# Late stage of a diffusion-backbone layer: gate products of two groups placed ahead of their merges, another PSUM pair order, and VectorE steps and transposes in other places

## The chip, the cores and the metric

One Trainium2 chip, 8 cores, all running the same program on their own share of the data, with no exchange between them. The metric is the device time in microseconds of the slowest core. TensorE (PE in rows) multiplies into PSUM, eight banks of 128 x 512 f32; VectorE (DVE) and ScalarE (ACT) empty these banks; GpSimd (POOL) works on SBUF and issues nearly all loads; SyncE (SP) issues a few loads and the stores. Each engine runs its own list in order and waits on semaphores where a step needs another engine's result. A group of matmuls that accumulate into a bank may start only when the readers of the bank's last contents have finished.

## What is computed

One layer, for 1024 context tokens and 512 latent tokens per core (with halos). The part that the change touches is the end of the mixer and the start of the feed-forward part:

```
def _merge(pool_out, na_out, gp, gn, w_pool_proj, w_na_proj, w_o):
    a = pool_out @ w_pool_proj
    b = na_out @ w_na_proj
    return (jax.nn.sigmoid(gp) * a + jax.nn.sigmoid(gn) * b) @ w_o
...
    x = x + ga * _merge(pool, na, gp, gn, w_pool_proj, w_na_proj, w_o)
    h = _modulated_norm(x, norm_ffn_g, sf, cf)
    x = x + gf * _conv_ffn(h, w_up, conv_w, conv_b, w_down)
```

`gp` and `gn` are the gates, columns of the input projection. `_modulated_norm` is an RMS norm with a scale and a shift. `_conv_ffn` is an up projection, a width-3 convolution over positions, `silu(a) * g`, and a down projection.

## The kernel before

Each engine has a function that walks the same lists of steps (plans), so a plan sets the order on all five engines at once. Five plans follow one another: keys and values, queries and context attention, latent attention with the context part of the merge (`_sample_plan`), the late stage (`_late_plan`), and the feed-forward part (`_ffn_plan`).

**End of `_sample_plan`.** The context merge runs beside the latent attention. Its last group is (7, 1): gate products MB and MD (TensorE L756, tanh on ScalarE L980), branch products MA and MC (L769), then on VectorE two scalings (tanh + 1) x product into `sb_th` (L1058) and their sum into `sb_mergedT_p` (L1050). VectorE also has the four steps DV of the last attention head pair: a copy out of PSUM (L1237), two reciprocals (L1245), and two products into `sb_naT_s` (L1050). These steps signal `O.na`, on which the first latent branch product SC waits, and the halo load on SyncE.

**`_late_plan`.** For each of 8 channel blocks oc of the latent tokens: SB and SD are gate products (L808, 16 matmuls of 257 columns each), tanh on ScalarE (L1019) into `sb_th2a` (even oc) or `sb_th2b` (odd oc); SA and SC are branch products (L819, 8 matmuls each), scaled on VectorE, and after SC the sum goes to `sb_mergedT_s`. The scaling of SA waits for the tanh of SB, that of SC for the tanh of SD. Among them stand, for token tiles k of 128: WO k, the output projection (L782, 2 x 8 matmuls of 512 columns, scaled by VectorE into one of three `sb_otmp`, added to the residual on GpSimd, L473); NQ k, sum of squares on ScalarE (L985); NR, the reciprocal root for four tiles, Ln and Exp on ScalarE (L873, L875) with a table load ahead of it and one ahead of the next tanh; NX k, scaling of a tile on VectorE into `sb_xh` (L1054); T2 (g, i), 8 transposes of four tiles (L793), emptied by ScalarE for even i (L997) and VectorE for odd i (L1055). The first T2 of a group needs the four NX of the group. WO 12 projects the two halo tokens and needs the sum of oc = 7.

**PSUM.** `Turns` hands out banks in a fixed rotation per name. The latent products of `_late_plan` take pairs from `trip`; the context products, then WO, take single banks 0 to 3 from `main`; attention scores used (4, 5); T2 uses 6 and 7. `take` makes TensorE wait for whatever last emptied the banks it gives, by whichever name they were taken.

**`_ffn_plan`.** F (h, t): up projection of channel block h for token part t, `a` and `g` halves of 8 matmuls (L845; L849 for the latent part t = 2), ScalarE L1042 and two VectorE steps L1058 for each half (the convolution, into `sb_tab`), silu on ScalarE (L1023), product on GpSimd (L514). T2 (2, i) transposes the latent tiles; TH transposes the halo tokens (L827) and has three small VectorE steps. F (0, 2) is the first that needs TH and all T2 (2, i). ROW are two products for the output gate (L562).

Of the kernel before, what the change touches and what calls it, by code (L numbers as in the profile page):

```python
# [13 lines left out]
D = 1024  # L14
# [128 lines left out]
def _sample_plan(chain):  # L143

    def pieces(m, oc, t):
        return [("P" + m, (oc, t, i)) for i in range(0, 6 if m in "BD" else 2, 2)] + [("M" + m, (oc, t))]

    dense = []  # L150
# [12 lines left out]
    total = 0.94 * sum(COST[d[0]] for d in dense)
    out, spent, av, div = [], 0, 0, []
    for i, s in enumerate(steps):
        out.append(("AS", s))
        out += chain[:2]
        chain = chain[2:]
        while dense and spent < total * (i + 1) / len(steps):
            spent += COST[dense[0][0]]  # L170
            out.append(dense.pop(0))

        while av <= i - (2 if steps[av][2] else 3):
            out.append(("AV", steps[av]))
# [12 lines left out]

def _late_plan():


    S = lambda oc, names: [("S" + n, oc) for n in names]
    NX = lambda *ks: [("NX", k) for k in ks]
    R = lambda a, b: [("NR", (a, b))]
    out = S(0, "BDAC") + S(1, "BD") + [("U", "g10")] + S(1, "AC") + [("WO", 0), ("WO", 1)] + [("U", "res%d" % t) for t in range(4, 8)] + [("NQ", 0), ("WO", 2), ("NQ", 1), ("WO", 3), ("NQ", 2)]
    out += S(2, "BD") + [("NQ", 3)] + R(0, 3) + NX(0) + S(2, "A") + NX(1) + S(2, "C") + NX(2) + S(3, "BD") + NX(3) + [("U", "g11"), ("T2", (0, 0)), ("T2", (0, 1))] + S(3, "AC") + [("U", "pn1"), ("T2", (0, 2)), ("WO", 4), ("T2", (0, 3)), ("WO", 5)]
    out += S(4, "BD") + [("NQ", 4), ("WO", 6), ("NQ", 5)] + S(4, "AC") + [("WO", 7), ("NQ", 6)] + S(5, "BD") + [("U", "up0"), ("NQ", 7)] + R(4, 7) + [("U", "res%d" % t) for t in range(8, 12)] + S(5, "A") + NX(4) + S(5, "C") + NX(5)
    out += S(6, "BD") + NX(6) + S(6, "A") + NX(7) + S(6, "C") + [("T2", (1, 0))] + S(7, "BD") + [("T2", (1, 1))] + S(7, "AC") + [("T2", (1, i)) for i in (2, 3)] + [("U", "up1"), ("WO", 12), ("U", "up2"), ("WO", 8), ("NQ", 12)] + R(12, 12) + NX(12)
    for k in range(8, 12):
        out += ([("WO", k + 1)] if k < 11 else []) + [("NQ", k)] + R(k, k) + NX(k)
    return out  # L200


def _ffn_plan():

    out = [("F", (0, 0)), ("F", (0, 1)), ("TH", 0), ("F", (1, 0)), ("T2", (2, 0)), ("T2", (2, 1)), ("F", (1, 1)), ("T2", (2, 2)), ("T2", (2, 3)),
           ("F", (2, 0)), ("F", (0, 2)), ("F", (1, 2)), ("ROW", 0), ("ROW", 1), ("F", (2, 1)), ("F", (2, 2))]
    return out + [("F", (h, t)) for h in range(3, 22) for t in range(3)]


def _write_program(known):  # L210
# [18 lines left out]
    def sb(name, shape, dt, off):  # L229
        return nc.alloc_sbuf_tensor_at("sb_" + name, shape, dt, offset=off)  # L230
# [16 lines left out]
    R = [sb("ring%d" % i, [128, 8, 512], BF16, R0_ + 8192 * i) for i in range(NRING)]  # L247
# [30 lines left out]
    T1, T2 = sb("T1", [128, 1088], F32, W + 58720), sb("T2", [128, 1088], F32, W + 63072)  # L278
# [1254 lines left out]
```

## Time and profile before

| | us |
|---|---|
| median of 3 runs (lowest, highest) | 813.01 (811.39, 813.94) |
| the profiled execution, its own time | 813.03 |
| its span, slowest core (core 3) | 811.5 |
| spans of the other seven cores | 806.3 to 810.9 |
| TensorE busy, share of the span | 736.8, 91% |
| VectorE busy | 472.7, 58% |
| ScalarE busy | 362.1, 45% |
| GpSimd busy | 224.7, 28% |

The span runs from the first to the last instruction of the core. Times in rows are counted from the span's start. A matmul's row ends later than the moment at which TensorE can start the next group, since matmuls overlap; what counts for TensorE's pace is the distance between starts. The end of the latent attention is at 354 us, the late stage runs to 455 us, the feed-forward part from there to the end.

### The profile page before, as it was taken

The numbers are of one execution on the slowest core, as the hardware profiler recorded it, in microseconds if no ns is written. First come the engines' busy times: TensorE is split into PE (matmuls) and PEld (weight loads), VectorE is DVE, ScalarE is ACT, GpSimd is POOL, SyncE is SP. The second block draws the span as 40 slices with busy tenths as digits, with TensorE's granted clock in tenths as the row PEclk, the third lists the DMA queues.
The fourth block names the chain that finished last, engine by engine and source line by source line (L and its number), as shares of the span: only waits on it lengthen the run. The fifth ranks groups of instructions, "written<-read, shape, count | busy, mean of one in ns | idle before, by whom it ended". The sixth has DMA issues, their size and how long they took to land.

```text
span 811.5 us, 14345 instructions; the slowest of 8 cores (806.3 to 811.5 us)
## 1 busy us (share of the span) xinstructions
PE 736.8 (91%) x4740; PEld 419.6 (52%) x4740; DVE 472.7 (58%) x716; ACT 362.1 (45%) x620; POOL 224.7 (28%) x248
## 2 busy tenths in 40 slices
PE   0566999988789999999898989999999999999997
PEld 0333555555445555565575455666555555544443
DVE  3155563478736656553535689888888888311112
ACT  3165455875464445422453655655665655100000
POOL 4124402500100010016242533344433344233320
PEclk9968999998899999999999999999999999999999
DMA  9999552498595875239629624722222222213111
GB/s 187 167 258 258 162 102 52 70 101 141 86 165 100 152 117 96 47 73 235 148 35 217 124 55 81 128 53 53 53 53 53 53 40 53 52 52 104 65 65 65
DMA packets 31146, 84.65 MB, mean 104 GB/s; under 512 B 7010, under 2 KB 16610, under 8 KB 25444
## 3 DMA queue, kind: packets, MB, share of 16 engines
q0 software_dynamic: 18432, 70.85, 46.8%
q1 hardware_dynamic: 12644, 12.89, 5.0%
q8 instruction: 41, 0.67, 0.3%
q14 instruction: 29, 0.24, 0.1%
HBM read 128.89 MB, written 10.49 MB: 172 GB/s over the span
## 4 chain that ended last, share of the span: by engine, by line
PE 78%; issue 5%; DMA 5%; DVE 5%; ACT 5%; POOL 2%; DVEq 0%; ACTq 0%; POOLq 0%
PE ps L845 17%; PE ps L864 14%; PE ps L849 9%; PE ps L756 6%; DMA sb_xin_b<-xp 5%; PE ps L782 4%; PE ps L769 3%; PE ps L808 3%; PE ps L645 2%; PE ps L720 2%; PE ps L623 2%; PE ps L634 2%; PE ps L735 2%; PE ps L609 2%; PE ps L699 2%
## 5 line engine op out<-in xcount | busy, mean ns | idle before, releaser
L1058 DVE SCALAR_TENSOR_TENSOR sb_tab<-ps,sb_cvec,sb_tab 128x510 f32<-128x510 f32 (+1 forms) x264 | 196.5, 749 | 30.6 <-ACT sb_tab L1042 12.1
L845 PE MATMUL ps<-sb_hT_p,sb_ring 128*128 128x512 bf16 x704 | 155.9, 379 | 0.3 <-DVE sb_tab L1058 0.3
L1042 ACT ACTIVATE sb_tab<-ps,sb_cvec 128x512 f32<-128x512 f32 x132 | 102.6, 779 | 94.3 <-PE ps L845 61.3
L514 POOL TENSOR_TENSOR sb_actT<-sb_tab 128x512 bf16<-128x512 f32 x66 | 83.9, 1271 | 147.8 <-ACT sb_tab L1023 147.8
L864 PE MATMUL ps<-sb_ring,sb_actT 128*128 128x512 bf16 x528 | 114.1, 379 | 0.0
L845 PEld LDWEIGHTS ps<-sb_hT_p,sb_ring 128*128 128x128 bf16 x704 | 68.6, 98 | 78.9 <-issue 0.8
L864 PEld LDWEIGHTS ps<-sb_ring,sb_actT 128*128 128x128 bf16 x528 | 51.7, 98 | 62.1
L849 PE MATMUL ps<-sb_hT_s,sb_ring 128*128 128x258 bf16 x704 | 81.0, 273 | 1.0 <-DVE sb_tab L1058 1.0
L849 PEld LDWEIGHTS ps<-sb_hT_s,sb_ring 128*128 128x128 bf16 x704 | 68.3, 97 | 14.7 <-issue 1.3
L1050 DVE TENSOR_TENSOR sb_ybuf<-ps,sb_GF 128x512 f32<-128x512 f32 x24 | 16.6, 692 | 93.3 <-PE ps L864 93.3
L966 ACT ACTIVATE sb_PT<-ps 128x514 bf16<-128x514 f32 (+1 forms) x72 | 44.3, 616 | 56.4 <-PE ps L720 55.8
L756 PE MATMUL ps<-sb_hT_p,sb_ring 128*128 128x512 bf16 x256 | 65.5, 385 | 0.8 <-ACT sb_pooled_p L971 0.8
L1058 DVE SCALAR_TENSOR_TENSOR sb_th<-sb_th,ps 128x512 f32<-128x512 f32 x32 | 21.8, 684 | 39.6 <-PE ps L769 39.4
L1023 ACT ACTIVATE sb_tab<-sb_tab 128x512 f32<-128x512 f32 x66 | 40.8, 620 | 0.0
L756 PEld LDWEIGHTS ps<-sb_hT_p,sb_ring 128*128 128x128 bf16 x256 | 25.1, 99 | 21.9 <-issue 2.2
L534 POOL TENSOR_TENSOR sb_ybuf<-sb_ybuf,sb_xres_p 128x512 f32<-128x512 f32 x16 | 20.3, 1268 | 53.4 <-DVE sb_ybuf L1050 53.1
L808 PE MATMUL ps<-sb_hT_s,sb_ring 128*128 128x257 bf16 x256 | 29.7, 274 | 3.6 <-DVE sb_th2a L1058 1.8
L1058 DVE SCALAR_TENSOR_TENSOR sb_otmp<-ps,sb_GA 128x512 f32<-128x512 f32 (+1 forms) x26 | 17.9, 689 | 25.2 <-PE ps L782 24.6
L720 PE MATMUL ps<-sb_Q_s,sb_KT_s 128*128 128x257 bf16 (+3 forms) x168 | 28.8, 264 | 0.8 <-ACT sb_PT L966 0.8
L782 PE MATMUL ps<-sb_ring,sb_mergedT_p 128*128 128x512 bf16 x128 | 28.4, 379 | 0.9 <-DVE sb_th2b L1058 0.9
L553 PE MATMUL ps<-sb_scb,sb_ring 128*128 128x2 bf16 x256 | 7.7, 164 | 23.6 <-DMA sb_ring<-w_mod 22.2
L808 PEld LDWEIGHTS ps<-sb_hT_s,sb_ring 128*128 128x128 bf16 x256 | 25.0, 98 | 8.0 <-issue 4.3
(190 smaller groups left out, 1034.1 us busy)
## 6 DMA issues: line engine op xcount, KB each, us to landing
sb_ring<-w_mod POOLq DMA_DIRECT2D x12, 1024.0 KB, 12.0
sb_ring<-w_in POOLq DMA_DIRECT2D x11, 1024.0 KB, 16.5
sb_ring<-w_up POOLq DMA_DIRECT2D x11, 1024.0 KB, 10.0
sb_ring<-w_pn POOLq DMA_DIRECT2D x4, 1024.0 KB, 11.5
sb_xres_p<-xp POOLq DMA_DIRECT2D x8, 512.0 KB, 10.9
sb_ring<-w_down POOLq DMA_DIRECT2D x4, 1024.0 KB, 8.1
yp<-sb_ybuf SPq DMA_DIRECT2D x16, 256.0 KB, 2.0
sb_EB<-eb POOLq DMA_DIRECT2D x4, 708.0 KB, 12.3
```

Source lines behind the costliest of these rows:

```text
L514: e.tensor_tensor(out=dst, in0=tab[:, s, 0, :], in1=tab[:, s, 1, :], op=ALU.mult).then_inc(*inc("act.T", k))
L720: i = e.matmul(ps[:, b + o, p0:p0 + n], lhsT=KT_s[:, j, kc0:kc0 + 128], rhs=qs(o, j)[:, t * 257 + q0:t * 257 + q0 + n], start=ctx, stop=Tr ...
L756: i = e.matmul(ps[:, b, :], lhsT=r[:, kc, o0:o0 + 128], rhs=hT_p[:, kc, t * 512:(t + 1) * 512], start=kc == 0, stop=kc == 7)
L782: i = e.matmul(ps[0:m, b, :], lhsT=lhs[:, kc, :], rhs=r[:, kc, :], start=kc == 0, stop=kc == 7)
L808: i = e.matmul(ps[:, b + t, 0:257], lhsT=r[:, kc, o0:o0 + 128], rhs=hT_s[:, kc, 383 + t * 257:640 + t * 257], start=kc == 0, stop=kc == 7)
L845: i = e.matmul(ps[:, b, :], lhsT=r[:, kc, o0:o0 + 128], rhs=hT_p[:, kc, t * 512:(t + 1) * 512], start=kc == 0, stop=kc == 7)
L849: i = e.matmul(ps[:, b + q, 0:258], lhsT=r[:, kc, o0:o0 + 128], rhs=hT2_s[:, kc, q * 256:q * 256 + 258], start=kc == 0, stop=kc == 7)
L864: i = e.matmul(ps[:, bs[oi], :], lhsT=actT[:, k, c0:c0 + 128], rhs=r[:, kk, :], start=k == 0, stop=k == 21)
L966: e.activation(out=PT4[:, n % 4, :].rearrange("p (o c) -> p o c", o=2)[:, :, 0:w], in_=ps[:, b:b + 2, 0:w], func=AF.Exp).then_inc(*inc("AS ...
L1023: e.activation(out=tab[:, s, 0, :], in_=tab[:, s, 0, :], func=AF.Silu).then_inc(*inc("cv.silu", k))
L1042: e.activation(out=dst, in_=src, func=AF.Identity, scale=cvc[:, ch, 1:2], bias=cvc[:, ch, 3:4]).then_inc(*inc("cv.%s0" % nm, k))
L1058: return e.scalar_tensor_tensor(out=out, in0=a, scalar=s, in1=b, op0=op0, op1=op1)
```

## The change

Only orders change; each engine runs the same instructions on the same shapes as before. Four places:

1. `_sample_plan`: the four last DV steps stand behind all that is left of the context merge, where they stood among it.
2. `_late_plan`: SB, SD of oc = 0 and of oc = 1 come first, then SA, SC of both. The T2 and NX steps stand in other places: the scalings of SA 2 and SC 2 and of SA 5 and SC 5 come ahead of NR and NX; the first T2 of group 0 comes behind SC 3, one T2 stands between the two halves of WO 4 and 5 and behind them; those of group 1 stand between SB 7, SD 7 and SA 7.
3. `trip` rotates as (4, 5), (2, 3), (0, 1), where it rotated as (0, 1), (2, 3), (4, 5).
4. `_ffn_plan`: T2 (2, 0) takes TH's place, two T2 follow F (1, 0), one follows F (1, 1), and TH stands behind that.

```
@@ _sample_plan
     div = [("DV", (3, 1, n)) for n in range(4)]
-    while dense or div:
-        out += dense[:3] + div[:1]
-        dense, div = dense[3:], div[1:]
+    out += dense + div
@@ _late_plan
-    out = S(0, "BDAC") + S(1, "BD") + [("U", "g10")] + S(1, "AC") + [("WO", 0), ("WO", 1)] + [("U", "res%d" % t) for t in range(4, 8)] + [("NQ", 0), ("WO", 2), ("NQ", 1), ("WO", 3), ("NQ", 2)]
-    out += S(2, "BD") + [("NQ", 3)] + R(0, 3) + NX(0) + S(2, "A") + NX(1) + S(2, "C") + NX(2) + S(3, "BD") + NX(3) + [("U", "g11"), ("T2", (0, 0)), ("T2", (0, 1))] + S(3, "AC") + [("U", "pn1"), ("T2", (0, 2)), ("WO", 4), ("T2", (0, 3)), ("WO", 5)]
-    out += S(4, "BD") + [("NQ", 4), ("WO", 6), ("NQ", 5)] + S(4, "AC") + [("WO", 7), ("NQ", 6)] + S(5, "BD") + [("U", "up0"), ("NQ", 7)] + R(4, 7) + [("U", "res%d" % t) for t in range(8, 12)] + S(5, "A") + NX(4) + S(5, "C") + NX(5)
-    out += S(6, "BD") + NX(6) + S(6, "A") + NX(7) + S(6, "C") + [("T2", (1, 0))] + S(7, "BD") + [("T2", (1, 1))] + S(7, "AC") + [("T2", (1, i)) for i in (2, 3)] + [("U", "up1"), ("WO", 12), ("U", "up2"), ("WO", 8), ("NQ", 12)] + R(12, 12) + NX(12)
+    out = S(0, "BD") + S(1, "BD") + [("U", "g10")] + S(0, "AC") + S(1, "AC") + [("WO", 0), ("WO", 1)] + [("U", "res%d" % t) for t in range(4, 8)] + [("NQ", 0), ("WO", 2), ("NQ", 1), ("WO", 3), ("NQ", 2)]
+    out += S(2, "BD") + [("NQ", 3)] + S(2, "AC") + R(0, 3) + NX(0) + S(3, "B") + NX(1) + S(3, "D") + [("U", "g11")] + NX(2) + S(3, "A") + NX(3) + S(3, "C") + [("U", "pn1"), ("T2", (0, 0)), ("T2", (0, 1)), ("WO", 4), ("T2", (0, 2)), ("WO", 5), ("T2", (0, 3))]
+    out += S(4, "BD") + [("NQ", 4), ("WO", 6), ("NQ", 5)] + S(4, "AC") + [("WO", 7), ("NQ", 6)] + S(5, "BD") + [("U", "up0"), ("NQ", 7)] + [("U", "res%d" % t) for t in range(8, 12)] + S(5, "AC") + R(4, 7) + NX(4)
+    out += S(6, "B") + NX(5) + S(6, "D") + NX(6) + S(6, "A") + NX(7) + S(6, "C") + [("T2", (1, 0))] + S(7, "B") + [("T2", (1, 1))] + S(7, "D") + [("T2", (1, 2))] + S(7, "AC") + [("T2", (1, 3)), ("U", "up1"), ("WO", 12), ("U", "up2"), ("WO", 8), ("NQ", 12)] + R(12, 12) + NX(12)
@@ _ffn_plan
-    out = [("F", (0, 0)), ("F", (0, 1)), ("TH", 0), ("F", (1, 0)), ("T2", (2, 0)), ("T2", (2, 1)), ("F", (1, 1)), ("T2", (2, 2)), ("T2", (2, 3)),
+    out = [("F", (0, 0)), ("F", (0, 1)), ("T2", (2, 0)), ("F", (1, 0)), ("T2", (2, 1)), ("T2", (2, 2)), ("F", (1, 1)), ("T2", (2, 3)), ("TH", 0),
@@ _write_program
-                  main=one(0, 1, 2, 3), pair=[(0, 1), (2, 3)], trip=[(0, 1), (2, 3), (4, 5)],
+                  main=one(0, 1, 2, 3), pair=[(0, 1), (2, 3)], trip=[(4, 5), (2, 3), (0, 1)],
```

VectorE at the end of the latent attention, before. `sb_th` rows are the scalings of context merge group (7, 1), `sb_naT_s` rows the last DV products, `sb_th2a` rows the scalings of SA 0 and SC 0:

```order
L1237 COPY sb_raw<-ps 128x514
L1245 RECIPROCAL sb_rc<-sb_raw 64x257 x2
L1050 TENSOR_TENSOR sb_naT_s<-sb_raw,sb_rc 64x257
L1058 SCALAR_TENSOR_TENSOR sb_th<-sb_th,ps 128x512 x2
L1050 TENSOR_TENSOR sb_mergedT_p<-sb_th 128x512
L1050 TENSOR_TENSOR sb_naT_s<-sb_raw,sb_rc 64x257
L1058 SCALAR_TENSOR_TENSOR sb_th2a<-sb_th2a,ps 128x514 x2
```

VectorE at the same place, after (lines are numbered two lower in the changed file):

```order
L1235 COPY sb_raw<-ps 128x514
L1056 SCALAR_TENSOR_TENSOR sb_th<-sb_th,ps 128x512 x2
L1048 TENSOR_TENSOR sb_mergedT_p<-sb_th 128x512
L1243 RECIPROCAL sb_rc<-sb_raw 64x257 x2
L1048 TENSOR_TENSOR sb_naT_s<-sb_raw,sb_rc 64x257 x2
L1056 SCALAR_TENSOR_TENSOR sb_th2a<-sb_th2a,ps 128x514 x2
```

The two scalings and the sum moved from behind the reciprocals to ahead of them.

VectorE at NX 0 to 3 (`sb_xh` rows) and the scalings of oc = 2 (`sb_th2a`) and oc = 3 (`sb_th2b`), before:

```order
L1054 TENSOR_SCALAR sb_xh_110<-sb_xres_p,sb_st_n 128x1024
L1058 SCALAR_TENSOR_TENSOR sb_th2a<-sb_th2a,ps 128x514
L1054 TENSOR_SCALAR sb_xh_110<-sb_xres_p,sb_st_n 128x1024
L1058 SCALAR_TENSOR_TENSOR sb_th2a<-sb_th2a,ps 128x514
L1050 TENSOR_TENSOR sb_mergedT_s<-sb_th2a 128x514
L1054 TENSOR_SCALAR sb_xh_110<-sb_xres_p,sb_st_n 128x1024 x2
```

And after:

```order
L1056 SCALAR_TENSOR_TENSOR sb_th2a<-sb_th2a,ps 128x514 x2
L1048 TENSOR_TENSOR sb_mergedT_s<-sb_th2a 128x514
L1052 TENSOR_SCALAR sb_xh_110<-sb_xres_p,sb_st_n 128x1024 x3
L1056 SCALAR_TENSOR_TENSOR sb_th2b<-sb_th2b,ps 128x514
L1052 TENSOR_SCALAR sb_xh_110<-sb_xres_p,sb_st_n 128x1024
```

The scalings of oc = 2 no longer stand behind NX 0 and NX 1; NX 3 now stands behind the scaling of SA 3.

TensorE at the head of the feed-forward part, before (L845 are F (h, 0) and F (h, 1), L827 is TH, L793 are T2 (2, i)):

```order
L845 MATMUL ps<-sb_hT_p,sb_ring_61 128x512 x32
L827 MATMUL ps<-sb_identB,sb_xhh 128x2 x8
L845 MATMUL ps<-sb_hT_p,sb_ring_61 128x512 x16
L793 MATMUL ps<-sb_identB,sb_xh_110 128x128 x16
L845 MATMUL ps<-sb_hT_p,sb_ring_61 128x512 x16
```

And after:

```order
L843 MATMUL ps<-sb_hT_p,sb_ring_61 128x512 x32
L791 MATMUL ps<-sb_identB,sb_xh_110 128x128 x8
L843 MATMUL ps<-sb_hT_p,sb_ring_61 128x512 x16
L791 MATMUL ps<-sb_identB,sb_xh_110 128x128 x16
L843 MATMUL ps<-sb_hT_p,sb_ring_61 128x512 x16
L791 MATMUL ps<-sb_identB,sb_xh_110 128x128 x8
L825 MATMUL ps<-sb_identB,sb_xhh 128x2 x8
```

TH moved from the first place to the last, with three small VectorE steps behind it. On GpSimd and SyncE the order of instructions is the same in both.

## Rows read from the trace of the kernel before

**Rows 1.** Stretches: length, busy of PE, PEld, DVE, ACT, POOL, PEclk, DMA, GB/s.
```profile
354.30:500.00 145.70, 135.13 (x945) 85.76 (x945) 85.38 (x130) 63.60 (x103) 56.26 (x58) 1.00 0.61 129
500.00:700.00 200.00, 200.00 (x1226) 119.44 (x1225) 169.20 (x227) 116.83 (x169) 80.06 (x70) 1.00 0.34 60
```

**Rows 2.** Waits, TensorE, 350 to 500 us: total, times, longest.
```profile
PE ps L793 <- DVE sb_xh L1054: 2.2, 3, 1.0
```

**Rows 3.** Timeline, last context merge: start, us, engine, line, [idle before <-releaser].
```profile
350.76 3.55 DVE L1245 RECIPROCAL sb_rc<-sb_raw 64x257 f32<-64x257 f32 x2
...
353.29 1.03 PE L769 MATMUL ps<-sb_naT_p,sb_ring 128*128 128x512 bf16 x4
354.34 0.42 DVE L1050 TENSOR_TENSOR sb_naT_s<-sb_raw,sb_rc 64x257 bf16<-64x257 f32 x1
354.69 1.27 DVE L1058 SCALAR_TENSOR_TENSOR sb_th<-sb_th,ps 128x512 f32<-128x512 f32 x2
...
356.10 3.69 PE L808 MATMUL ps<-sb_hT_s,sb_ring 128*128 128x257 bf16 x32 [1.78 <-DVE sb_th L1058]
```

**Rows 4.** Timeline, SC 1 and the start of WO 0.
```profile
365.82 1.04 PE L819 MATMUL ps<-sb_naT_s,sb_ring 128*128 128x257 bf16 x8
...
366.97 0.69 DVE L1058 SCALAR_TENSOR_TENSOR sb_th2b<-sb_th2b,ps 128x514 f32<-128x514 f32 x1 [0.19 <-PE ps L819]
...
367.81 13.97 PE L782 MATMUL ps<-sb_ring,sb_mergedT_p 128*128 128x512 bf16 x64 [0.94 <-DVE sb_th2b L1058]
```

**Rows 5.** Timeline, end of WO 3, then SB 2, SD 2 and SA 2.
```profile
381.62 3.70 PE L808 MATMUL ps<-sb_hT_s,sb_ring 128*128 128x257 bf16 x32
...
381.95 0.69 DVE L1058 SCALAR_TENSOR_TENSOR sb_otmp<-ps,sb_GA 128x512 f32<-128x512 f32 x1 [1.04 <-PE ps L782]
...
385.15 1.05 PE L819 MATMUL ps<-sb_pooled_s,sb_ring 128*128 128x257 bf16 x8
```

**Rows 6.** Timeline, SB 3, NX 0, tanh of SB 3, SD 3.
```profile
386.92 1.93 PE L808 MATMUL ps<-sb_hT_s,sb_ring 128*128 128x257 bf16 x16
...
389.17 0.75 DVE L1054 TENSOR_SCALAR sb_xh<-sb_xres_p,sb_st_n 128x1024 bf16<-128x1024 f32 x1 [6.53 <-ACT sb_st_n L875]
...
390.38 0.60 ACT L1019 ACTIVATE sb_th2b<-ps 128x514 f32<-128x514 f32 x1
...
390.67 1.93 PE L808 MATMUL ps<-sb_hT_s,sb_ring 128*128 128x257 bf16 x16 [1.82 <-DVE sb_th2a L1058]
```

**Rows 7.** Timeline, T2 (1, 0): three transposes, then five.
```profile
427.66 0.58 PE L793 MATMUL ps<-sb_identB,sb_xh 128*128 128x128 bf16 x3
...
429.29 0.44 PE L793 MATMUL ps<-sb_identB,sb_xh 128*128 128x128 bf16 x5 [1.04 <-DVE sb_xh L1054]
```

**Rows 8.** Timeline, sum of oc = 7 and the start of WO 12.
```profile
436.38 0.70 DVE L1050 TENSOR_TENSOR sb_mergedT_s<-sb_th2b 128x514 bf16<-128x514 f32 x1
...
437.44 2.75 PE L782 MATMUL ps<-sb_ring,sb_mergedT_s 128*2 128x512 bf16 x12 [1.06 <-DVE sb_mergedT_s L1050]
```

**Rows 9.** Timeline, head of the feed-forward part: T2 (2, 1), its emptying, F (1, 2).
```profile
460.74 6.14 DVE L1058 SCALAR_TENSOR_TENSOR sb_tab<-ps,sb_cvec,sb_tab 128x510 f32<-128x510 f32 x8
...
467.70 0.61 PE L793 MATMUL ps<-sb_identB,sb_xh 128*128 128x128 bf16 x8 [1.13 <-DVE sb_hT_s L1050]
...
470.48 0.99 DVE L1055 TENSOR_SCALAR sb_hT_s<-ps,sb_G2F,sb_modF 128x512 bf16<-128x512 bf16 x2
...
480.65 3.68 PE L849 MATMUL ps<-sb_hT_s,sb_ring 128*128 128x258 bf16 x32 [1.03 <-DVE sb_tab L1058]
```

**Rows 10.** Output projection weights: GpSimd's issue, then us from issue to landing.
```profile
354.86 0.53 POOL L351 DMA_DIRECT2D sb_ring<-w_o  x1 [31.89 <-PE ps L769]
sb_ring<-w_o POOLq DMA_DIRECT2D x1, 1024.0 KB, 10.4
```

**Rows 11.** Stretches, a wait of TensorE ahead of the stage, and what followed.
```profile
192.00:196.00 4.00, 1.31 (x12) 0.81 (x11) 3.68 (x8) 1.95 (x4) 0.00 (x0) 0.91 1.08 153
196.00:200.00 4.00, 4.00 (x35) 2.50 (x34) 3.07 (x3) 0.87 (x2) 0.00 (x0) 0.66 0.92 174
```

## The prediction

> **What bounds the kernel now.** I read the page's busy shares first: TensorE is busy 91% of the span, no other engine above 58%. Then the stretches [rows 1]: from 500 to 700 us TensorE is busy all of the time, so whatever the stage ahead of it gains or loses arrives at the end one for one; from 354.3 to 500 us it lacks 10.6 us in 145.7, and this is the only part that the change touches. Third, who ends TensorE's waits there: VectorE ends every one of them, none is ended by a DMA. The sum is therefore a list of TensorE's waits before and after. The other seven cores show the same list at the same distances.
>
> How a wait is priced. 64 matmuls of 512 columns take 381.62 - 367.81 = 13.81 us from start to start, 0.216 each [rows 4, 5]; 32 of 257 columns take 3.53, 0.110 each [rows 5]. So SB or SD takes 1.77, SA or SC 0.88, half a WO 1.73, F (h, 0) or a whole WO 3.45. A transpose moves a quarter of 512 columns: 0.054, 0.43 for eight, an estimate from the same rows. A printed wait is about 0.17 less than TensorE really loses, because the last matmul's row includes its tail: MC (7, 1) starts at 353.29, four matmuls need 0.86, the next group could start at 354.15 and starts at 356.10, so it loses 1.95 where 1.78 is printed [rows 3]. VectorE starts a scaling 0.33 after a 512-column group could be followed (381.95 against 381.62) [rows 5] and 0.27 after a 257-column one (366.97 against 366.70); it takes 0.69, and TensorE starts 0.14 behind its end [rows 4].
>
> **The change, part by part**, in order of time, each as TensorE's loss before and after.
>
> (a) SB 0. Before it takes banks (0, 1), which MA and MC (7, 1) hold until VectorE has scaled them, behind 3.55 us of reciprocals and a product: loss 1.95 [rows 3]. Now it takes (4, 5), free since the last attention exp, long before. SD 0 takes (2, 3), which hold the gates of (7, 1) and are emptied by tanh alone, and SB 1 takes (0, 1): it starts at 354.15 + 3.53 = 357.7, and with the reciprocals behind, both scalings end at about 353.29 + 0.86 + 0.33 + 0.69 = 355.2. Loss 0: gain 1.95. The price is that `sb_naT_s` comes later: sum until 356.0, reciprocals 3.55, two products 0.42 each, so 360.5 instead of 357.2. SC 0 needs it, but stands behind four gate products and SA 0, at 354.15 + 7.06 + 0.88 = 362.1. Cover 1.6 us. On SyncE the halo load waits for it too, 3.3 us later; the tile is used some 80 us on.
>
> (b) WO 0. Its bank (2, 3) is held by SC 1 in both orders, 8th use in a rotation of three. Before, TensorE could follow at 366.70 and starts at 367.81: loss 1.11 [rows 4]. Now four branch products run without gates between them, 0.88 apart, and VectorE owes two scalings and a sum for each pair. Counted from the first scaling: second at 0.88 (product), sum at 1.67, third at about 2.35, fourth at 2.97 where the product alone would allow 2.65. Loss 1.11 + 0.3 = 1.4: cost 0.3, between 0.2 and 0.45.
>
> (c) SB 2. With the new rotation it takes (0, 1), which WO 3 has just filled, where before it took (4, 5). WO 3's second half is scaled at 381.95 + 0.69 = 382.64, TensorE would start at 382.78, and did start at 381.62 [rows 5]: a new loss of 1.16, certain by the bank lists.
>
> (d) SD 3. Before it waits for the scaling of SA 2, which stands behind NX 0 and with it behind the whole root: it could start at 386.92 + 1.77 = 388.69 and starts at 390.67 [rows 6], loss 1.99. Now both scalings of oc = 2 stand ahead of NX 0: gain 1.99. What is late next is tanh of SB 3 behind the table load, which SC 3's pair needs: NX 0 and tanh keep their distance of 1.2 [rows 6] and move with SD 2 by -0.49 (1.95 - 0.3 - 1.16), so it ends at 390.98 - 0.49 = 390.5 and lets TensorE go at 390.63. SC 3 comes 9.72 (four gate and three branch products) behind SB 2 at 381.13, so at 390.85. No wait, by 0.2 us.
>
> (e) T2 (0, 0). Before, two waits for NX rows, 2.2 in all three minus the 1.04 of group 1 [rows 2, 7], with tails 1.45. Now TensorE reaches it at 391.73 and does three transposes until 391.9; NX 3 stands behind the scaling of SA 3 (391.1 to 391.8), takes about 0.7 and ends at 392.5, TensorE goes on at 392.64: loss 0.75, gain 0.7.
>
> (f) SB 5 has the fate of SB 2: (0, 1) straight behind WO 7: cost 1.16. SC 4 waits 0.3 for WO 6 in both.
>
> (g) T2 (1, 0). Before, three transposes at 427.66 and five at 429.29 [rows 7]: eight could be done by 428.1 and are by 429.58, loss 1.48, and SA 6 ahead of it loses about 0.2 behind a scaling that waits for the root. Now, as in (e), one wait of 0.75: gain 0.96.
>
> (h) WO 12 waits for the sum of oc = 7. Before: sum from 436.38 to 437.08, start 437.44, possible at 436.22: loss 1.22 [rows 8]. Two T2 stood between SC 7 and it, now one: 0.43 less cover: cost 0.45.
>
> Late stage: -1.95 + 0.3 + 1.16 - 1.99 - 0.7 + 1.16 - 0.96 + 0.45 = -2.5.
>
> (i) Head of the feed-forward part. Before, T2 (2, 1) loses 1.3 (1.13 printed) because TH's three small steps stand on VectorE behind eight convolution steps [rows 9]. Now T2 takes banks 6 and 7 without TH: this is gone. In a frame where F (0, 0) starts as before: T2 (2, 3) needs the bank of T2 (2, 1), whose emptying (0.99) stands behind four more convolution steps (6.14 / 8 = 0.77 each): eight steps from 460.74 end at 466.9, four more at 470.0, emptying at 470.95, TensorE 471.1, which it reaches at 470.3: 0.8 lost. Then F (0, 2) needs TH, which now follows four further convolution steps and the emptying of T2 (2, 3): VectorE 471 + 3.1 + 1.0 + 0.75 = 475.8, against 475.94 before. TensorE arrives some 0.5 earlier (1.3 + 0.05 - 0.8) and waits. F (1, 2) waits for the convolution of F (0, 2) as before (1.03 printed) [rows 9]. So what was won at T2 (2, 1) is lost again at the next two places: between -0.4 and +0.3, I take -0.1, since VectorE's chain, which sets F (0, 2) and F (1, 2), does the same work. ScalarE empties T2 (2, 0) 1.4 us ahead of the first step of F (1, 0); VectorE is busy until then anyway.
>
> Loads. GpSimd's list is the same; the gate image behind SD 1 is issued 4 us earlier, behind the residual tiles in the queue, so it delays none. The output weights are issued at 354.86 and land 10.4 later, at 365.3 [rows 10]; WO 0 wants them at 366.1 to 366.3 now. Cover about 0.9 us, where it was 2.5.
>
> **Sum.** -2.5 - 0.1 = -2.6 in a span of 811.5: 808.9. The execution's own time is 813.03, 1.5 above its span and equal to the median of 813.01. I round the gain to 2.5, since two covers of 0.2 and 0.9 us can only take from it: **810.5 us**. A measurement of this kernel can tell about 0.3% (2.4 us) from no change, so the forecast lies on that bound.
>
> **Rivals.**
> 1. The gain is eaten on its way: VectorE's backlog at (b) is 0.5 more, tanh of SB 3 and SB 6 come too late for SC 3 and SC 6 (covers 0.2, price 0.3 each), the head costs 0.3. For it: all these steps are chains of VectorE and ScalarE with nearly no slack. That leaves -1.2: 811.8.
> 2. The head gives what it promises: T2 (2, 3) and F (0, 2) don't wait as computed (0.8 + 0.4), or NX 3 and NX 7 come sooner: -3.8: 809.2. Against it: VectorE has no idle time there before [rows 9].
> 3. Slower: TensorE's clock falls. Ahead of this stage TensorE was busy 1.31 of 4 us, after a wait for VectorE, and in the next 4 us the granted clock was 0.66 on average, between its levels of 2.4 and 1.2 GHz [rows 11]: 0.34 x 4 = 1.4 us, with the 0.91 ahead 1.7. Three such falls cost 5.1 and end 2.6 us above before, at 815.6; from two on the change is slower. For it: the new order puts waits of 1.2 to 1.6 where there were none, at SB 2 and SB 5. Against it: between 354.3 and 500 us the clock was 1.00 with waits of up to 1.99 [rows 1, 6], and the longest now is about 1.7.
> The Trainium skill has a rule for this, in "TensorE: Matmul & The Clock Gate", section "A second HAM failure mode: psum-queue depth-cycling": short idle times between groups that cycle through PSUM banks can make the clock go back and forth. By that rule the old order should have lost clock here as well; the trace disagrees, with 1.00 over all of these waits. By the rule the time would be rival 3's 815.6; I weigh it by the trace.
> 4. The output weights land late: one us later than before and WO 0 waits 0.1 to 0.3; it needs 3.5 us to cancel the gain. The queue is nearly full there. Part of rival 1.
> 5. The change does not do what it says: excluded for the order, which was read engine by engine, and for the banks, which follow from it.
>
> **Chances.** Forecast, gain of 1.7 to 3.3: 0.72. Rival 1 with 4: 0.14. Rival 2: 0.07. Rival 3: 0.07. The forecast's own range is divided by the bound of 2.4 nearly in half, so: faster by over 0.3% 0.38 + 0.07 = 0.45, within 0.3% 0.34 + 0.14 = 0.48, slower 0.07. The range leaves out the slow end and a little of the fast one: 809.0 to 812.5.
>
> **What would show it.** In the profile after: no wait ahead of SB 0; WO 0 at a printed 1.2 to 1.3; new printed waits of 1.0 for VectorE's `sb_otmp` ahead of SB 2 and SB 5; none at SD 3; one wait of 0.6 in the first T2 of groups 0 and 1; 1.5 ahead of WO 12, which starts 2.5 us earlier than before against MC (7, 1); at the head no wait at T2 (2, 1), 0.6 at T2 (2, 3), 0.2 to 0.5 at F (0, 2), 1 at F (1, 2); PEclk 1.00 from 354 us on; TensorE full from 500 us on. The prediction is wrong if the output weights end WO 0's wait, if the clock falls in this stage, or if the stage gains 2.5 us and the end does not.

## The result and the profile after

| | before | after |
|---|---|---|
| median of 20 runs, us | 812.62 | 810.64 |
| the profiled execution, its own time | 813.03 | 809.77 |
| its span (core 3) | 811.5 | 808.2 |
| TensorE busy, share of the span | 91% | 91% |

The ratio of the times is 0.9975, with a 95% interval of 0.9967 to 0.9983: 2.0 us less, between 1.4 and 2.7. The whole interval lies below 1, so the gain is real, though it is smaller than the 0.3% (2.4 us) that the prediction took for the least that a measurement can tell. The median is 0.1 us from the forecast of 810.5. (Runs in which one group of four cores ran at a lower clock are left out of the ratio.)

In the profile the gain is easier to see than in the times. The cores reach the end of the latent attention at different moments, from 348.7 to 353.9 us before the change, and the slowest sets the time. From there on they march alike. So I use one **distance** for each core: from the start of the last matmul of MC (7, 1) to the start of the last matmul of the down projection. The view of one line's instructions gives both; here core 0 after, first and last start at the end of each row:

```profile
L767 PE MATMUL ps<-sb_naT_p,sb_ring x64: 376/379/380, 216.6 to 350.6; 128*128 128x512 bf16 x64
L862 PE MATMUL ps<-sb_ring,sb_actT x528: 379/379/379, 687.0 to 800.7; 128*128 128x512 bf16 x176
```

That is 800.7 - 350.6 = 450.1. Over the eight cores it is 452.7 to 452.8 before and 449.8 to 450.1 after: every core gains 2.6 to 3.0 us, 2.7 in the middle. The times' interval just reaches this value. Why the times show 0.7 less isn't shown: the single executions of one kernel lie over 3 us apart, and what the distance leaves out is the part ahead of MC (7, 1), where the cores differ by up to 5 us from one another.

TensorE's timeline after, core 3, from the end of the latent attention (start, us, engine, line, operation, [idle before <- releaser]; lines are two lower than before: L806 gates, L817 branches, L780 WO, L791 T2, L843 and L847 F):

```profile
352.90 1.03 PE L767 MATMUL ps<-sb_naT_p,sb_ring 128*128 128x512 bf16 x4
353.77 7.23 PE L806 MATMUL ps<-sb_hT_s,sb_ring 128*128 128x257 bf16 x64
...
365.71 13.97 PE L780 MATMUL ps<-sb_ring,sb_mergedT_p 128*128 128x512 bf16 x64 [1.18 <-DVE sb_th2b L1056]
380.70 3.69 PE L806 MATMUL ps<-sb_hT_s,sb_ring 128*128 128x257 bf16 x32 [1.01 <-DVE sb_otmp L1056]
...
392.18 0.89 PE L791 MATMUL ps<-sb_identB,sb_xh 128*128 128x128 bf16 x13 [0.56 <-DVE sb_xh L1052]
...
400.71 3.70 PE L806 MATMUL ps<-sb_hT_s,sb_ring 128*128 128x257 bf16 x32
...
414.38 3.69 PE L806 MATMUL ps<-sb_hT_s,sb_ring 128*128 128x257 bf16 x32 [1.01 <-DVE sb_otmp L1056]
...
425.87 0.44 PE L791 MATMUL ps<-sb_identB,sb_xh 128*128 128x128 bf16 x5 [0.56 <-DVE sb_xh L1052]
...
434.46 17.53 PE L780 MATMUL ps<-sb_ring,sb_mergedT_s 128*2 128x512 bf16 x80 [1.51 <-DVE sb_mergedT_s L1048]
```

Four waits of [rows 2, 3, 6, 7] are gone or shorter (SB 0, SD 3, the first T2 of either group), and four stand where none or a shorter one stood (SB 2 and SB 5, WO 0 with 1.18 for 0.94, WO 12 with 1.51 for 1.06). 353.77 is SB 0, 0.87 behind MC (7, 1), with all four gate products in one row: no wait at SB 0 nor at SB 1. 380.70 is SB 2 and 414.38 SB 5, each with the new wait for VectorE's scaling of the WO tile ahead (`sb_otmp`). There is no row with a wait at SD 3, where 1.82 was printed [rows 6]. Of before, two starts are needed beside those of [rows 3 to 8], SB 4 and SB 5:

```profile
404.35 3.70 PE L808 MATMUL ps<-sb_hT_s,sb_ring 128*128 128x257 bf16 x32
416.85 3.70 PE L808 MATMUL ps<-sb_hT_s,sb_ring 128*128 128x257 bf16 x32
```

The head of the feed-forward part after, same core:

```profile
459.51 3.61 PE L843 MATMUL ps<-sb_hT_p,sb_ring 128*128 128x512 bf16 x16 [0.17 <-DVE sb_tab L1056]
...
467.99 0.61 PE L791 MATMUL ps<-sb_identB,sb_xh 128*128 128x128 bf16 x8 [0.52 <-DVE sb_hT_s L1053]
...
472.69 3.68 PE L847 MATMUL ps<-sb_hT_s,sb_ring 128*128 128x258 bf16 x32 [0.25 <-DVE sb_hT_s L1048]
477.39 3.68 PE L847 MATMUL ps<-sb_hT_s,sb_ring 128*128 128x258 bf16 x32 [1.03 <-DVE sb_tab L1056]
```

The 1.13 at T2 (2, 1) [rows 9] became 0.52 at T2 (2, 3) and 0.25 at F (0, 2), which needs TH. And the stretches that answer to [rows 1]:

```profile
354.00:500.00 146.00, 138.09 (x966) 87.53 (x964) 91.49 (x135) 65.10 (x106) 58.25 (x60) 1.00 0.63 131
500.00:700.00 200.00, 200.00 (x1220) 118.77 (x1218) 166.21 (x222) 114.56 (x167) 77.79 (x67) 1.00 0.35 62
```

TensorE lacks 7.9 us of this stretch, where it lacked 10.6; behind 500 us it is full and the clock is 1.00 in both.

### The profile page after: what moved, and what is told of

Read it like the earlier page. It is cut to its first block, busy times and chain, and to the rows that moved or that the text cites. A ratio compares the mean times of both kernels' runs of the same rounds, so it can differ in the third digit from the quotient of the medians.

```text
span 808.2 us, 14345 instructions; the slowest of 8 cores (803.8 to 808.2 us)
## 1 busy us (share of the span) xinstructions
PE 736.5 (91%) x4740; PEld 419.6 (52%) x4740; DVE 473.2 (59%) x716; ACT 361.1 (45%) x620; POOL 224.4 (28%) x248
## 4 chain that ended last, share of the span: by engine, by line
PE 79%; issue 5%; DVE 5%; DMA 4%; ACT 4%; POOL 1%; DVEq 0%; ACTq 0%; POOLq 0%
PE ps L843 17%; PE ps L862 14%; PE ps L847 9%; PE ps L754 7%; DMA sb_ring<-w_mod 4%; PE ps L780 4%; PE ps L806 4%; PE ps L767 3%; PE ps L643 2%; PE ps L718 2%; PE ps L733 2%; PE ps L621 2%; PE ps L632 2%; PE ps L607 2%; PE ps L697 2%
## 5 line engine op out<-in xcount | busy, mean ns | idle before, releaser
L843 PE MATMUL ps<-sb_hT_p,sb_ring 128*128 128x512 bf16 x704 | 155.9, 379 | 0.2 <-DVE sb_tab L1056 0.2
L843 PEld LDWEIGHTS ps<-sb_hT_p,sb_ring 128*128 128x128 bf16 x704 | 68.6, 98 | 78.9 <-issue 0.7
L847 PE MATMUL ps<-sb_hT_s,sb_ring 128*128 128x258 bf16 x704 | 81.0, 273 | 1.3 <-DVE sb_tab L1056 1.0
L847 PEld LDWEIGHTS ps<-sb_hT_s,sb_ring 128*128 128x128 bf16 x704 | 68.3, 97 | 15.2 <-issue 2.0
L806 PE MATMUL ps<-sb_hT_s,sb_ring 128*128 128x257 bf16 x256 | 29.6, 274 | 2.0 <-DVE sb_otmp L1056 2.0
L780 PE MATMUL ps<-sb_ring,sb_mergedT_p 128*128 128x512 bf16 x128 | 28.4, 379 | 1.2 <-DVE sb_th2b L1056 1.2
L349 POOL DMA_DIRECT2D sb_ring<-w_mod x12 | 6.5, 552 | 80.6 <-PE ps L551 31.4
```

What stands on the lines that cost most here:

```text
L780: i = e.matmul(ps[0:m, b, :], lhsT=lhs[:, kc, :], rhs=r[:, kc, :], start=kc == 0, stop=kc == 7)
L806: i = e.matmul(ps[:, b + t, 0:257], lhsT=r[:, kc, o0:o0 + 128], rhs=hT_s[:, kc, 383 + t * 257:640 + t * 257], start=kc == 0, stop=kc == 7)
L843: i = e.matmul(ps[:, b, :], lhsT=r[:, kc, o0:o0 + 128], rhs=hT_p[:, kc, t * 512:(t + 1) * 512], start=kc == 0, stop=kc == 7)
L847: i = e.matmul(ps[:, b + q, 0:258], lhsT=r[:, kc, o0:o0 + 128], rhs=hT2_s[:, kc, q * 256:q * 256 + 258], start=kc == 0, stop=kc == 7)
```

## The experiments

All are read by the distance, in one profiled execution of each kernel with its eight cores; "middle" is their median. Within one execution the cores spread by 0.1 to 0.6 us, except where the text says more, and a second profile of the changed kernel gave 449.8 to 450.1 again. The times of the parts undone or alone, mostly of one execution each, are not used, since executions of one kernel lie over 3 us apart.

### One part of the change undone at a time

**Old place of the reciprocals.**

```
-    out += dense + div
+    while dense or div:
+        out += dense[:3] + div[:1]
+        dense, div = dense[3:], div[1:]
```

> The changed kernel, with the last four reciprocals and products of the attention put back between the dense steps, as before the change. Read as the distance from the last matmul group of MC (7, 1) to the last down-projection matmul on each core: 452.8 us before the change, 450.0 after it. My theory: once the pairs of banks rotate from (4, 5), TensorE needs the scalings of (7, 1) only at SB 1, 4.4 us behind MC (7, 1), and with the reciprocals ahead of them they end at 2.7; so this part of the change buys nothing: no wait at SB 0 or SB 1, distance 450.0 (449.8 to 450.2). Rival: the place of the reciprocals is what frees SB 0: a wait of 0.8 to 2 us comes back there, distance 450.8 to 452.

Measured: 449.8 to 450.3, middle 450.1, and the waits as in the changed kernel. Given the new rotation of the banks, the moved reciprocals buy nothing. The 450.3 is core 5, on which the output weights took 11.3 us to land and ended WO 0's wait:

```profile
366.80 13.97 PE L782 MATMUL ps<-sb_ring,sb_mergedT_p 128*128 128x512 bf16 x64 [1.46 <-DMA sb_ring<-w_o]
```

WO 0 starts 13.09 us behind MC (7, 1) there, 12.81 in the changed kernel: the load can use up the cover of 0.9 us at this place too.

**Old rotation of the banks.**

```
-   trip=[(4, 5), (2, 3), (0, 1)]
+   trip=[(0, 1), (2, 3), (4, 5)]
```

> The changed kernel with the old rotation of the bank pairs, (0, 1) first, and the new order of everything else. My theory: the rotation alone moves three waits. SB 0 takes (0, 1) again and waits for the scalings of (7, 1), which end 1.9 us behind the start of MC (7, 1): loss 1.15. SB 2 and SB 5 take (4, 5), free long before: 1.16 less at each. The distance is 450.0 + 1.15 - 2.32 = 448.8, so the old rotation would be better with the new order. Rival: the waits at SB 2 and SB 5 were only a cover of the chain to the rows that T2 (0, 0) and T2 (1, 0) wait for, and come back there: distance 450.0 + 1.15 = 451.2.

Measured: middle 448.8 (448.6 to 449.2). TensorE, core 0:

```profile
356.18 7.23 PE L806 MATMUL ps<-sb_hT_s,sb_ring 128*128 128x257 bf16 x64 [0.94 <-DVE sb_th L1056]
...
393.42 0.89 PE L791 MATMUL ps<-sb_identB,sb_xh 128*128 128x128 bf16 x13 [0.56 <-DVE sb_xh L1052]
```

The wait at SB 0 is back with 0.94 printed, those at SB 2 and SB 5 are gone, and the transposes wait 0.56 as before: the rival, in which the rows for T2 would be late, is out. **The new rotation costs the change 1.2 us.** It frees SB 0 and pays for it twice.

**Old head of the feed-forward part.** `_ffn_plan` as before the change.

> The changed kernel with the old order at the head of the feed-forward part (TH ahead of the last T2 group). My theory: this part gained 0.28 us (F (1, 2) starts 2.87 earlier in the changed kernel where F (0, 0) starts 2.59 earlier), so the distance is 450.3, the wait ahead of T2 (2, 1) is back with 1.1 us printed and those at T2 (2, 3) and F (0, 2) are gone. Rival 2 of the prediction, the head gives all of the wait at T2 (2, 1): distance 451.1 or more.

Measured: middle 450.3, with the wait of before:

```profile
467.76 0.61 PE L791 MATMUL ps<-sb_identB,sb_xh 128*128 128x128 bf16 x8 [1.13 <-DVE sb_hT_s L1048]
```

**Old order of the late stage.** `_late_plan` as before the change.

> The changed kernel with the old order of the late stage alone; bank pairs, reciprocals and the feed-forward head stay new. My theory: SB 0 is free by its banks, but SC 0 comes 5.3 us behind MC (7, 1) while its input, merged behind the reciprocals, is ready at 7.1: a wait of 1.9 us at SC 0 in place of that at SB 0. SD 3 has its wait of 2.0 back, T2 (0, 0) 1.45, T2 (1, 0) with SA 6 1.7, WO 12 1.2, WO 0 1.1, and the new waits at SB 2 and SB 5 (1.16 each) stay since they come from the banks: 12 us against 7.2 in the changed kernel, distance 454.9, which is worse than before the change. Rival: the order of the late stage isn't what gained, the banks and the reciprocals are: distance at or below 451.

Measured: 454.9 to 455.0. Core 0:

```profile
362.24 1.04 PE L817 MATMUL ps<-sb_naT_s,sb_ring 128*128 128x257 bf16 x8 [1.91 <-DVE sb_naT_s L1048]
...
384.51 3.69 PE L806 MATMUL ps<-sb_hT_s,sb_ring 128*128 128x257 bf16 x32 [1.01 <-DVE sb_otmp L1056]
...
393.56 1.93 PE L806 MATMUL ps<-sb_hT_s,sb_ring 128*128 128x257 bf16 x16 [1.82 <-DVE sb_th2a L1056]
```

The moved reciprocals need the four gate products in front of SC 0; without them SC 0 waits 1.91 for its input. The order of the late stage is worth 4.9 us in the company of the other parts.

### One part of the change alone, on the kernel before

> The kernel before with the new order of the late stage alone; old rotation of bank pairs, old place of the reciprocals, old head of the feed-forward part. My theory: this part holds all of the gain. SB 0 keeps its 1.95; SD 3 (-1.99), T2 (0, 0) (-0.7) and T2 (1, 0) with SA 6 (-0.96) gain, WO 0 (+0.3) and WO 12 (+0.45) lose, and SB 2 and SB 5 have no wait, since the old rotation gives them (4, 5): 452.8 - 2.9 = 449.9, as good as the whole change. Rival: without the new rotation or the moved reciprocals the wait at SB 0 grows or moves to SD 1: 451 or more.

> The kernel before with the last reciprocals and products of the attention moved behind the dense steps and nothing else. My theory: SB 0 waits for the scalings 1.15 instead of 1.95, but the merged input of SC 0 is ready 7.1 us behind MC (7, 1) and SC 0 would come at 6.4: it waits 0.9. No gain: 452.9. Rival: the wait at SB 0 shrinks by 0.8 and nothing comes in its place: 452.0.

> The kernel before with the new rotation of the bank pairs, (4, 5) first, and nothing else. My theory: SB 0 loses its wait of 1.95, and SB 2 and SB 5 get one of 1.16 each, behind WO 3 and WO 7 on the same banks: 452.8 - 1.95 + 2.32 = 453.2. Rival: the wait at SB 0 is gone and those at SB 2 and SB 5 are hidden in the old order: 450.9.

| kernel before with | distance, middle of 8 cores | expected |
|---|---|---|
| nothing | 452.8 | |
| the late stage's order | 449.8 (449.7 to 450.1) | 449.9 |
| the reciprocals moved | 452.9 (452.8 to 453.1) | 452.9 |
| the rotation | 453.2 (453.1 to 453.2) | 453.2 |

In the kernel with the late order alone, these are its waits at SB 0 and at the first T2 of either group (core 0):

```profile
356.04 7.23 PE L808 MATMUL ps<-sb_hT_s,sb_ring 128*128 128x257 bf16 x64 [1.78 <-DVE sb_th L1058]
...
393.27 0.89 PE L793 MATMUL ps<-sb_identB,sb_xh 128*128 128x128 bf16 x13 [0.56 <-DVE sb_xh L1054]
...
425.79 0.44 PE L793 MATMUL ps<-sb_identB,sb_xh 128*128 128x128 bf16 x5 [0.56 <-DVE sb_xh L1054]
```

The 1.78 at SB 0 is kept, and SD 3, SB 2 and SB 5 have no wait. So one part, the late stage's order, holds all of the gain, 2.9 us. With the old rotation the reciprocals are worth some 0.7 beside it, by subtraction and not by a run of that pair (449.8 against 448.8 with reciprocals and head, 0.3 of which is the head's), with the new one nothing. The rotation cost time both alone (0.4) and beside the rest (1.2).

In the kernel with the reciprocals moved alone, the wait at SB 0 shrinks from 1.78 to 0.94 and this comes in its place (core 4):

```profile
360.49 1.04 PE L817 MATMUL ps<-sb_naT_s,sb_ring 128*128 128x257 bf16 x8 [0.81 <-DVE sb_naT_s L1048]
```

### Banks of their own: a version that beats both

The new waits at SB 2 and SB 5, and 1.4 at WO 0, come only from which pair of banks a group is given. `trip` may be a list of 32 pairs instead of three that rotate. Pair (6, 7), used by the transposes, is free at SC 1, SD 2, SA 4 and SD 5:

```
-   trip=[(4, 5), (2, 3), (0, 1)]
+   trip=[(4, 5), (2, 3), (0, 1), (4, 5), (2, 3), (0, 1), (4, 5), (6, 7),
+         (4, 5), (6, 7), (0, 1), (2, 3), (4, 5), (0, 1), (2, 3), (4, 5),
+         (4, 5), (0, 1), (6, 7), (4, 5), (2, 3), (6, 7), (4, 5), (2, 3),
+         (0, 1), (4, 5), (2, 3), (0, 1), (4, 5), (2, 3), (0, 1), (4, 5)]
```

> The changed kernel with a list of bank pairs of its own for the 32 gate and branch groups in place of a rotation of three: it also uses (6, 7) where no transpose has them, and puts no group on a pair that the group or the w_o tile just ahead has filled. My theory: waits of banks alone are at WO 0 (1.4 lost), SB 2 (1.16), SC 4 (0.3) and SB 5 (1.16); with the list they go, and WO 0 then stands 11.4 us behind MC (7, 1) while the output weights land at 12.0 (issued 1.57 behind it, 10.4 long): it waits 0.5 for a DMA. 450.0 - 4.0 + 0.5 = 446.5 for the distance from MC (7, 1) to the last down-projection matmul, and 3.5 us less than the changed kernel in the time, 5.5 less than before the change. Rival: VectorE's chain to the normed rows has no slack, and what TensorE gains ahead of T2 (0, 0) and T2 (1, 0) it waits there: distance 449 to 450, time as the changed kernel.

The second one also moves a transpose:

```
-  ... S(7, "D") + [("T2", (1, 2))] + S(7, "AC") + [("T2", (1, 3)), ...
+  ... S(7, "D") + S(7, "AC") + [("T2", (1, 2)), ("T2", (1, 3)), ...
```

> As e5_pairs_own, with the transpose T2 (1, 2) moved from ahead of SA 7 to behind SC 7, as it stood before the change. My theory: it hides 0.43 of the wait ahead of WO 12: 446.1. Rival: the merged rows of oc = 7 are no earlier or later than before and the transpose waits itself for its bank: 446.5 as e5.

> The changed kernel itself, beside e5 and e6 on the same chip, for a direct comparison: distance 450.0, and in the time 0.25% below the kernel before.

| kernel (executions) | distance, mean of 8 cores (range) | median time, us | ratio to before (95%) |
|---|---|---|---|
| before (10) | 452.8 | 812.99 | |
| after (6) | 450.0 (449.8 to 450.1) | 810.42 | 0.9967 (0.9955 to 0.9979) |
| pairs of its own (5) | 446.4 (446.1 to 446.9) | 806.45 | 0.9923 (0.9910 to 0.9937) |
| and T2 (1, 2) behind SC 7 (4) | 445.8 (445.4 to 446.7) | 805.62 | 0.9910 (0.9897 to 0.9924) |

Both are faster than either kernel, the last by 7.4 us against before. The waits that banks alone had made are gone, the transposes' 0.56 did not grow, and the rival falls. The spread over the cores is new, and it is the loads. All eight cores would reach WO 0 at the same distance; where the output weights took 10.2 to 10.5 us to land (cores 0, 3, 4, 7) WO 0 waits 0.5 to 0.7, where they took 7.8 to 8.8 (cores 1, 2, 5, 6) it does not. Issue to landing on core 7, then on core 1; which cores get the longer one differs from execution to execution (last section):

```profile
sb_ring<-w_o POOLq DMA_DIRECT2D x1, 1024.0 KB, 10.5
...
sb_ring<-w_o POOLq DMA_DIRECT2D x1, 1024.0 KB, 8.0
```

WO 0 on core 3, where the releaser is named:

```profile
362.98 9.22 PE L780 MATMUL ps<-sb_ring,sb_mergedT_p 128*128 128x512 bf16 x42 [0.68 <-DMA sb_ring<-w_o]
```

On cores 0, 4 and 7 the row names VectorE's `sb_th2b`, which ran beside the wait; that can't be the cause, since WO 0 no longer takes a bank of SC 1 and starts ahead of that step's end on cores 1 and 6.

Moving T2 (1, 2) gave 0.6 rather than the 0.43 of eight transposes: the same 0.6 that the changed kernel loses at WO 12 on seven cores (step (h) below). WO 12's printed wait falls from 1.67 to 1.06 (core 6):

```profile
428.85 17.53 PE L780 MATMUL ps<-sb_ring,sb_mergedT_s 128*2 128x512 bf16 x80 [1.06 <-DVE sb_mergedT_s L1048]
```

**The list of pairs on the kernel before**, nothing else changed (SA 0, SB 1, SD 1 and SA 1 get other pairs than above, since the order of the groups differs):

```
-   trip=[(0, 1), (2, 3), (4, 5)]
+   trip=[(4, 5), (2, 3), (6, 7), (0, 1), (4, 5), (2, 3), (0, 1), (6, 7), ... then as above
```

> The kernel before with a list of bank pairs of its own, and nothing else changed: no order, no reciprocals, no feed-forward head. My theory: the waits at SB 0 (1.95), WO 0 (1.11 less 0.5 for the output weights' landing) and SC 4 (0.3) go, those at SD 3 (2.0), T2 (0, 0) (1.45), T2 (1, 0) with SA 6 (1.7) and WO 12 (1.2) stay, since data and not banks set them: distance 452.8 - 2.9 = 449.9, as good as the whole change. Rival: VectorE, still behind the reciprocals, gives the wait at SB 0 back at WO 0 or SC 0: 451 to 452.

Measured: mean 449.9, from 449.4 to 451.1 (809.61 us in its one execution): as good as the whole change without moving one instruction. The spread is again the load of the output weights, at its worst on core 6:

```profile
364.65 13.97 PE L782 MATMUL ps<-sb_ring,sb_mergedT_p 128*128 128x512 bf16 x64 [1.50 <-DMA sb_ring<-w_o]
```

### What a long wait does to the clock

In the DV step, for the last pair of reciprocals only:

```
+    for n_ in range(2 if (j, t) == (3, 1) else 0):
+        e.reciprocal(out=r[h, :], in_=raw[64 - 64 * o:128 - 64 * o, o, :])...
+        e.wait_ge(...)
     e.reciprocal(out=r[h, :], in_=raw[64 - 64 * o:128 - 64 * o, o, :])...
```

> The kernel before, with the last two reciprocals of the attention, which stand on VectorE ahead of the scaling of (7, 1), made three times each (the result is the same). Four more of 1.78 us delay the scaling by 7.1, so TensorE waits 9 us instead of 1.95 at SB 0. Without any effect on the clock the distance from MC (7, 1) to the last down-projection matmul is 452.8 + 7.1 = 459.9, and the granted clock stays 1.00 behind the wait. By the prediction's rival 3, where a wait of this kind brought the granted clock to 0.66 over 4 us, 1.4 us more: 461.3, with a granted clock below 1 in the few us behind SB 0. I expect the second, since this wait is far longer than the 1.99 that cost no clock.

Measured: 462.1 to 462.3 on seven cores and 463.4 on the eighth (core 5). Core 0, the timeline and the stretches (length, busy of PE, PEld, DVE, ACT, POOL, PEclk, DMA share, GB/s):

```profile
349.94 1.03 PE L769 MATMUL ps<-sb_naT_p,sb_ring 128*128 128x512 bf16 x4
360.20 5.52 PE L808 MATMUL ps<-sb_hT_s,sb_ring 128*128 128x257 bf16 x32 [9.23 <-DVE sb_th L1058]
```
```profile
352.00:356.00 4.00, 0.00 (x0) 0.00 (x0) 3.87 (x3) 0.00 (x0) 2.68 (x6) 0.72 0.84 139
356.00:360.00 4.00, 0.00 (x0) 0.00 (x0) 3.87 (x5) 0.00 (x0) 0.00 (x0) 0.50 0.99 253
360.00:364.00 4.00, 3.80 (x18) 2.70 (x19) 1.17 (x3) 0.05 (x1) 0.00 (x0) 0.50 1.11 228
364.00:368.00 4.00, 4.00 (x39) 3.54 (x37) 1.10 (x2) 1.15 (x2) 0.00 (x0) 1.00 0.99 158
```

During a wait of 9.23 us the granted clock fell to 0.50, the level of 1.2 GHz, and stayed there until about 364. The 32 gate products took 5.52 instead of 3.69 [rows 3]: 1.8 us more, on core 5 6.56 and 2.9 more. The wait itself came out 0.3 longer than 7.1 more (SB 0 is 10.26 behind MC (7, 1), 2.81 before). So on seven cores the distance is 2.4 us above 459.9, most of it the clock's, where the expectation had 1.4. The mechanism of rival 3 is real, but no wait of up to 1.99 us in this stage set it off. The one ahead of rival 3's fall [rows 11] is printed with 2.69, core 3 before:

```profile
195.09 3.53 PE L692 MATMUL ps<-sb_hT_s,sb_ring 128*128 128x265 bf16 x16 [2.69 <-DVE sb_Q_s L1058]
```

TensorE's other work around it differs from the late stage's, and what exactly sets the fall off stays open.

## Why the prediction came out right

Losses follow from starts, core 3, each taken against the start named ahead of it (MC (7, 1) is its first matmul here, 0.65 ahead of the last, from which the distance counts):

| step | predicted gain (+) or cost (-) | measured | from |
|---|---|---|---|
| (a) SB 0 | +1.95 | +1.94 | 2.81 and 0.87 behind MC (7, 1) |
| (b) WO 0 | -0.3 | -0.23 | 11.71 and 11.94 behind SB 0 |
| (c) SB 2 | -1.16 | -1.18 | 13.81 and 14.99 behind WO 0 |
| (d), (e) SD 3, T2 (0, 0) | +1.99 + 0.7 | +2.72 | SB 4, 22.73 and 20.01 behind SB 2 |
| (f) SB 5 | -1.16 | -1.17 | 12.50 and 13.67 behind SB 4 |
| (g), (h) T2 (1, 0), WO 12 | +0.96 - 0.45 | +0.51 | 20.59 and 20.08 behind SB 5 |
| (i) head | +0.1 | +0.28 | WO 12 to F (1, 2): 43.21 and 42.93 |
| sum | +2.6 | +2.87 | 127.36 and 124.49 behind MC (7, 1) |

The late stage came out at 2.59 against 2.5 here. On the other seven cores WO 12 starts 3.15 behind SC 7 instead of 3.00 and prints 1.67, so (h) cost 0.6 there and not 0.45: their total is 2.6 to 2.8. VectorE's sum ends 2.65 behind SC 7 on either kind of core; TensorE starts 0.36 behind it on core 3 and 0.51 on core 0. Why stays open.

- **(a)** by banks and not by the reciprocals, as the step said: shown by undoing either. That `sb_naT_s` comes later and is covered by 1.6 us also holds: it ends 7.1 behind MC (7, 1) and SC 0 starts at 8.8 (rows below, after, core 3). The experiment with the old late order shows what this cover is worth.

```profile
359.13 0.88 DVE L1048 TENSOR_TENSOR sb_naT_s<-sb_raw,sb_rc 64x257 bf16<-64x257 f32 x2
...
361.72 1.04 PE L817 MATMUL ps<-sb_naT_s,sb_ring 128*128 128x257 bf16 x8
```

- **(c), (f)** were called certain by the bank lists, and each is taken away by the old rotation and by the list of pairs, and stays when the reciprocals, the head or the late order are put back.
- **(d)** The cover of 0.2 us for SC 3 held; no wait is printed there.
- **(i) was mis-sized**, the one term off by more than 0.1 on core 3: I took 0.1 of a range from -0.3 to 0.4, and it was 0.28. T2 (2, 3) waits 0.52 where 0.6 was expected, and F (0, 2) 0.25, at the low end of 0.2 to 0.5. With the old head the distance is 0.3 longer, so the value is shown twice.
- **Loads**: the output weights did not end a wait of WO 0 in the changed kernel. The cover of 0.9 us was computed with core 3's 10.4 us to landing; the next version that took 1.4 us off WO 0 ran into it on just the cores where the load is that long, and with the old place of the reciprocals one core ran into it with WO 0 where it is here. The cover held by its size and by the luck of no load above 10.7 us in the changed kernel's profiles.
- **The last step, from the sum to the time,** rounded 2.6 down to 2.5. The times show 2.0 (1.4 to 2.7) in 20 runs and 2.7 (1.7 to 3.7) in the second comparison, the distance 2.7. Both intervals hold 2.7, the first just; nothing in the traces asks for a loss between the stage and the end. That the median came within 0.1 us of the forecast is partly luck: the forecast took 2.5 from 813.01, while the median of the 20 runs before is 812.62, 0.4 lower, and that after lies 2.0 under it and not 2.5, so that the two differences nearly cancel. The agreement that counts is that of the terms in the table.

Of the rivals, 1 (1.2 us left of the gain) is out by the distance on every core. 2 (head gives 1.3) is out by the head's 0.3. 3 (the clock) did not occur: PEclk is 1.00 from 354 us through ten printed waits of up to 1.51 us on core 3 and 1.67 on the others. The rule that the prediction cites beside it, from the Trainium skill's "TensorE: Matmul & The Clock Gate", section "A second HAM failure mode: psum-queue depth-cycling" (in a kernel of 512-column matmuls, short idle times between groups that cycle through banks make the clock go back and forth), does not show in these rows either. 4 did not occur here; it did in the kernels that reach WO 0 earlier, and on one core of the one with the reciprocals put back. 5 was excluded, and each row of the table above bears the order and the banks out.

## What to carry to other kernels

A rotation of banks is a schedule too. Moving its start frees one group and ties others to whoever filled that bank last; list for each group the previous holder, what empties it and when, and choose banks by that list. Here a list of pairs alone, in the old order, gained as much as four edits together, and a list on top of them, with one transpose moved, 4.2 us more.

Undo parts one at a time and also try each alone: a bundle with a small gain can hold a part that costs. Where the cores reach a stage up to 5 us apart, measure a stage by the distance between two of its own instructions.

When a wait goes, write down the cover of the next one in time, loads too, and take a load's longest time over cores and executions: the same one took 8 us on one core and 10.5 on another.

## What was not expected of the hardware

- One 1 MB load of weights, issued at the same place on all cores, takes 7.8 to 8.8 us on four cores and 10.2 to 10.5 on the other four in one execution. I had taken the value of one core. It is not a property of the core: over the 14 profiles the time runs from 7.8 to 11.7 us, and of two neighbouring cores (0 and 1, 2 and 3, and so on) the one that reaches MC (7, 1) later, counted from its own span's start, has the longer load, in 55 of 56 pairs. Core 0 in the changed kernel (first matmul of MC (7, 1) at 349.97, core 1 at 351.54), then in the first version with pairs of its own (351.83, core 1 at 348.85):

```profile
sb_ring<-w_o POOLq DMA_DIRECT2D x1, 1024.0 KB, 8.3
...
sb_ring<-w_o POOLq DMA_DIRECT2D x1, 1024.0 KB, 10.3
```

  Why the later core's load is the longer one was not tested.
- The price of a lost clock after a long wait of TensorE differs by core, 1.8 us on core 0 and 2.9 on core 5 for the same 32 matmuls, since the clock came back at different moments behind their start: at about 364 us on core 0, 3.8 behind it, and within 368 to 370 us on core 5, over 5 us behind it. Core 5, where SB 0 starts at 362.95:

```profile
366.00:368.00 2.00, 2.00 (x11) 1.42 (x10) 0.00 (x0) 0.60 (x1) 0.00 (x0) 0.50 1.17 260
368.00:370.00 2.00, 2.00 (x16) 1.58 (x15) 0.00 (x0) 0.34 (x1) 0.00 (x0) 0.78 0.96 147
```
